# Attention with queries on partitions, woven between the matmul groups of the input projection

## What was changed

Phases A and B become one function, `mixer`, and phase C becomes `ffn`.

- Projection: the rotary halves are laid out so that one product serves both terms; 22 groups a tile for 26. It has three banks for six, and one bank for transposes.
- Attention: 512 jobs of four blocks. Queries are on the partitions of the scores. Per block PE makes one matmul of 256 columns (with q of one head, and zeros in the other head's 64 rows), VectorE adds the mask and keeps the minimum of the negated sum in one `tensor_tensor_reduce`, ScalarE takes the exponential with that value as its bias. PE transposes the result (two 128x128 per block), VectorE copies it to SBUF, and PE multiplies it by V, 65 columns at a time. ScalarE (group B) or VectorE (group A, with the division) copies the result out.
- The branches of group B are stored separately with their kept maxima, loaded again and joined on GpSimd and stored as `osc`.
- Order: a span's attention jobs stand between the matmul groups of tiles four later, 32 jobs to a tile, from tile 4 on. What is left runs after the projection.
- Casting of the later weights is on GpSimd. The loads of `Wo`, `Wg` and `Wu` are issued when the projection has ended.
- `ffn` has the same matmuls. Squares and scaling of the final norm are moved into the next round's first groups, and the front stages of the next round are spaced differently.

```diff
-NEG = -30000.0
-NCOLW = 2944
+NEG = -1.0e30
+NCOLW = 2432
...
-    usc = nc.dram_tensor("usc", [S, 16 * 65], F32, kind="Internal").ap()
+    usc = nc.dram_tensor("usc", [4, S, 396], F32, kind="Internal").ap()
+    osc = nc.dram_tensor("osc", [S, D], F32, kind="Internal").ap()
...
+        NXS, NMM, NO = 3, 3, 4
+        LT, LP = 2, 3
+        NG = 22
...
+        sps = [ps("sps%d" % i, [128, 2, 256]) for i in range(2)]
+        tpf = ps("tpf", [128, 512])
+        tpb = tpf[:].bitcast(BF16).rearrange("p (t k q) -> p t k q", t=4, k=2)
+        pv_full = ps("pv", [128, 512])
+        pv = pv_full[:, 0:260].rearrange("p (t d) -> p t d", t=4)
...
+        passes = []
+        for s in range(NSP):
+            for c in range(4):
+                passes.append(("B", s, c))
+            for c in range(4):
+                passes.append(("A", s, c))
+        jobs = []
+        first_of, ends = [], []
+        for p, (kind, s, c) in enumerate(passes):
+            first_of.append(len(jobs))
+            for br in ((0, 1, 2) if kind == "B" else (0,)):
+                for q in range(4):
+                    for h in range(2):
+                        jobs.append((p, kind, s, c, br, q, h))
...
+        def pe_scores(J):
+            p, kind, s, c, br, q, h = jobs[J]
+            dl, i = DILS[br], p % 2
+            if J == first_of[p]:
+                pe.wait_ge(d_q[i], nq[p])
+                pe.wait_ge(d_k[i], nk[p])
+            for pair in range(2):
+                if J >= 1:
+                    pe.wait_ge(s_max, 4 * (J - 1) + 2 * pair + 2)
+                for t in (2 * pair, 2 * pair + 1):
+                    off = unit_off(br, q, t)
+                    lhsT = at["qz"][i][h][:, off:off + dl * 127 + 1:dl]
+                    if has_prev(s, br, q, t):
+                        k0 = 2048 + off - 128 * dl
+                        ins = pe.matmul(sps[pair][:, t % 2, :], lhsT=lhsT,
+                                        rhs=at["kb"][i][:, k0:k0 + dl * 255 + 1:dl], start=True, stop=True)
+                    else:
+                        k0 = 2048 + off
+                        ins = pe.matmul(sps[pair][:, t % 2, 128:256], lhsT=lhsT,
+                                        rhs=at["kb"][i][:, k0:k0 + dl * 127 + 1:dl], start=True, stop=True)
+                ins.then_inc(s_sc, 1)
+        def pe_trans(J):
+            p, kind, s, c, br, q, h = jobs[J]
+            pe.wait_ge(s_exp, J + 1)
+            if J:
+                pe.wait_ge(s_cp, J)
+            for t in range(4):
+                for part in ((0, 1) if has_prev(s, br, q, t) else (1,)):
+                    ins = pe.transpose(out=tpb[:, t, part, :], in_=at["P"][J % 3][:, t, part * 128:(part + 1) * 128],
+                                       identity=idb_t[:])
+            ins.then_inc(s_tr, 1)
+
+        def pe_pv(J):
+            p, kind, s, c, br, q, h = jobs[J]
+            vg = J // 8
+            if J % 8 == 0:
+                pe.wait_ge(d_v[vg % 2], nv[vg])
+            pe.wait_ge(s_cp, J + 1)
+            if J and evA[J - 1]:
+                pe.wait_ge(s_eva, evA[J - 1])
+            if J and evB[J - 1]:
+                pe.wait_ge(s_evb, evB[J - 1])
+            for t in range(4):
+                parts = (0, 1) if has_prev(s, br, q, t) else (1,)
+                vi = v_index(br, q, t)
+                for part in parts:
+                    ins = pe.matmul(pv[:, t, :], lhsT=at["PT"][J % 2][:, t, part, :],
+                                    rhs=at["vt"][vg % 2][:, vi[part], 65 * h:65 * h + 65], start=(part == parts[0]),
+                                    stop=(part == 1))
+            ins.then_inc(s_pv, 1)
+
+        def pe_step(i):
+            if i < NJ:
+                pe_scores(i)
+            if 0 <= i - LT < NJ:
+                pe_trans(i - LT)
+            if 0 <= i - LP < NJ:
+                pe_pv(i - LP)
+
...
+        def dve_max(J):
+            p, kind, s, c, br, q, h = jobs[J]
+            vg = J // 8
+            if kind == "B" and J % 8 == 0:
+                dve.wait_ge(d_mk[vg % 2], nmk[vg])
+            if J >= 2:
+                dve.wait_ge(s_exp, J - 1)
+            if kind == "B" and h == 0 and pair_no[J // 2] >= 3:
+                n = pair_no[J // 2]
+                dve.wait_ge(d_us[n % 3], 16 * (n // 3))
+            mask = mkA[:, :] if kind == "A" else at["mk"][vg % 2][:, h, :]
+            for t in range(4):
+                if t % 2 == 0:
+                    dve.wait_ge(s_sc, 2 * J + t // 2 + 1)
+                lo = 0 if has_prev(s, br, q, t) else 128
+                dve.tensor_tensor_reduce(out=at["ssb"][J % 2][:, t, lo:256], in0=sps[t // 2][:, t % 2, lo:256],
+                                         in1=mask[:, lo:256], scale=-0.125 if kind == "A" else -1.0,
+                                         scalar=nsink_t[:, 2 * c + h:2 * c + h + 1] if kind == "A" else 3.0e38,
+                                         op0=ALU.add, op1=ALU.min, accum_out=neg_max(J, t)).then_inc(s_max, 1)
+
+        def dve_copy_pt(J):
+            dve.wait_ge(s_tr, J + 1)
+            if J >= 2:
+                dve.wait_ge(s_pv, J - 1)
+            dve.tensor_copy(out=at["PT"][J % 2][:].rearrange("p t k q -> p (t k q)"),
+                            in_=tpb[:].rearrange("p t k q -> p (t k q)")).then_inc(s_cp, 1)
+
+        def dve_finish_a(J):
...
+        def dve_step(i):
+            if i < NJ:
+                dve_max(i)
+            if 0 <= i - LT < NJ:
+                dve_copy_pt(i - LT)
+            J = i - LP
+            if 0 <= J < NJ and jobs[J][1] == "A":
+                dve_finish_a(J)
+            for what, jn in joins.get(i, []):
+                if what == "run":
+                    dve_join_min(jn)
+
+        def act_step(i):
+            if i < NJ:
+                p, kind, s, c, br, q, h = jobs[i]
+                if i >= 3:
+                    act.wait_ge(s_tr, i - 2)
+                for t in range(4):
+                    act.wait_ge(s_max, 4 * i + t + 1)
+                    lo = 0 if has_prev(s, br, q, t) else 128
+                    ins = act.activation(out=at["P"][i % 3][:, t, lo:256], in_=at["ssb"][i % 2][:, t, lo:256],
+                                         func=AF.Exp, scale=-1.0, bias=neg_max(i, t))
+                ins.then_inc(s_exp, 1)
+                if kind == "A":
+                    if evA[i] > 4:
+                        act.wait_ge(s_eva, evA[i] - 4)
+                    act.activation(out=at["wa"][i % 4][:], in_=at["nmA"][i % 4][:], func=AF.Exp, scale=1.0,
+                                   bias=sink_t[:, 2 * c + h:2 * c + h + 1]).then_inc(s_wa, 1)
+            J = i - LP
+            if 0 <= J < NJ and jobs[J][1] == "B":
+                act.wait_ge(s_pv, J + 1)
+                act.activation(out=at["usb"][pair_no[J // 2] % 3][:, :, jobs[J][6], 0:65], in_=pv, func=AF.Copy
...
+        FRONT = {0: ("x", 0), 4: ("t", 0), 5: ("x", 1), 9: ("t", 1), 10: ("x", 2), 14: ("t", 2), 15: ("x", 3),
+                 19: ("t", 3)}
+        events = [("x", 0), ("x", 1), ("t", 0), ("x", 2), ("t", 1), ("x", 3), ("t", 2), ("t", 3), ("prep", 0)]
+        wj = 0
+        step = 0
+        for T in range(NT):
+            for l in range(NG):
+                events.append(("g", NG * T + l))
+                if l in FRONT and T + 1 < NT:
+                    events.append((FRONT[l][0], 4 * (T + 1) + FRONT[l][1]))
+                if T >= 1 and l % 4 == 2 and wj < NJW:
+                    events.append(("w", wj))
+                    wj += 1
+                if INTERLEAVED and T >= 4:
+                    while step < 32 * (T - 4) + (32 * (l + 1)) // NG - 12:
+                        events.append(("a", step))
+                        step += 1
+        n_proj = len(events)
+        while step < NSTEP:
+            events.append(("a", step))
+            step += 1
+
+        def sp_program(part):
+            for what, n in part:
+                if what == "x":
+                    if n >= 1 and n + NXS - 1 < NTT:
+                        sp_load_x(n + NXS - 1)
+                elif what == "g":
...
+        def ffn_weights():
+
+            Wg = nc.alloc_sbuf_tensor("Wg", [128, 8, DFF], BF16, side="right")
+            Wu = nc.alloc_sbuf_tensor("Wu", [128, 8, DFF], BF16, side="right")
+            Wo = nc.alloc_sbuf_tensor("Wo", [128, 8, D], BF16, side="right")
+            return Wg, Wu, Wo
+
+        weights = ffn_weights()
...
+        sp.dma_start(out=weights[2][:], in_=wbf_o.rearrange("(k p) c -> p k c", p=128)).then_inc(d_w[0], 16)
+        for j, (W, src) in enumerate(((weights[0], wbf_g), (weights[1], wbf_u))):
+            for k0 in range(0, 8, 2):
+                rows = slice(k0 * 128, (k0 + 2) * 128)
+                sp.dma_start(out=W[:, k0:k0 + 2, :],
+                             in_=src[rows, :].rearrange("(k p) c -> p k c", p=128)).then_inc(d_w[1 + j], 16)
+        run(events[n_proj:])
...
-    after_phase(phase_a())
-    after_phase(phase_b())
-    phase_c()
+    done, weights, d_w = mixer()
```

(139 more changed lines are left out.)

1345 lines of the change are left out of this document (749 added, 596 removed), and 3 rows, old and new, of the table AHEAD.

## The program it belongs to

```python
h = rmsnorm(x, g_attn)
qa, ka, va, qb, kb, vb = split(h @ w_in + b_in)        # 8 / 2 / 2 and 8 / 8 / 8 heads of 64
# A: rotary positions, sliding window of 128, grouped K and V, one sink logit per head
oa = banded_attention(rope(qa), rope(ka), va, 127, sinks=sinks)
# B: three branches (window, dilation) = (128,1), (512,4), (2048,16), with a bias by distance
for window, dil in DILATED_BRANCHES:
    o, lse = banded_attention(sub(qb, dil), sub(kb, dil), sub(vb, dil), window // dil, bias=rel)
ob = sum(softmax(lses) * outs)
mixed = concatenate([rmsnorm(oa, g_out_a), rmsnorm(ob, g_out_b)])
x = x + mixed @ w_o
h = rmsnorm(x, g_ffn)
x = x + (silu(h @ w_gate) * (h @ w_up)) @ w_down       # hidden width 2816
y = rmsnorm(x, g_final)
```

## Baseline

| | |
|---|---|
| median of 3 runs | 5193.82 us (5185.23 to 5193.9) |
| profiled execution | 5181.28 us, span of its slowest core 5180.1 us |
| busy share of the span | PE 85%, VectorE 37%, ScalarE 31%, GpSimd 8% |
| PE on the chain that ended last | 71% of the span |
| DMA | 211,643 packets, 374.17 MB |

### One profiled run, no edit

One profiled execution on the slowest core, in us unless ns is written; L12 is line 12 of the kernel. 1 busy time (PEld: TensorE's weight loads), 2 busy tenths in 40 slices (PEclk: granted clock), 3 DMA queues, 4 the chain that ended last, 5 costly groups with the idle time before them and its releaser, 6 DMA issues.

```text
span 5180.1 us, 88512 instructions; the slowest of 8 cores (5150.8 to 5180.1 us)
## 1 busy us (share of the span) xinstructions
PE 4408.5 (85%) x31696; PEld 2986.9 (58%) x31696; DVE 1921.7 (37%) x3289; ACT 1601.6 (31%) x2938; POOL 389.4 (8%) x631
## 2 busy tenths in 40 slices
PE   3767777877879999899985999999999998999999
PEld 1333333455556676566764666666666666666666
DVE  2333333355655555455542322332232233223222
ACT  2222222143434444344432222222222222222222
POOL 0011101100010000000000000000000000000000
PEclk9888888955555555555557999999999999999999
DMA  5455444333242102222005110111011101101110
GB/s 182 141 179 177 149 124 119 95 84 85 67 128 59 36 24 59 71 59 59 18 17 189 50 50 30 46 50 50 26 50 50 38 37 50 50 29 46 50 44 23
DMA packets 211643, 374.17 MB, mean 72 GB/s; under 512 B 30096, under 2 KB 147472, under 8 KB 208144
## 3 DMA queue, kind: packets, MB, share of 16 engines
q1 hardware_dynamic: 211216, 368.49, 22.9%
HBM read 243.49 MB, written 124.94 MB: 71 GB/s over the span
## 4 chain that ended last, share of the span: by engine, by line
PE 71%; DMA 7%; DVE 7%; issue 6%; ACT 5%; SPq 2%; POOL 1%; ACTq 0%; DVEq 0%; POOLq 0%
PE pg L938 16%; PE acc L641 14%; PE pm L952 12%; PE mm L269 11%; PE sps L614 6%; PE pm L920 5%; PE sps L617 4%; DMA uin<-usc 3%; PE tpu L657 2%; DVE ssb L736 1%; PE tp L260 1%; DVE uin L1081 1%; DMA qkt<-ob 1%; ACT junk L297 1%; ACT accsb L711 1%
## 5 line engine op out<-in xcount | busy, mean ns | idle before, releaser
L736 DVE TENSOR_TENSOR ssb<-sps,masks 128x512 f32<-128x512 f32 x1024 | 706.2, 691 | 635.2 <-ACT pT L702 347.6
L702 ACT ACTIVATE pT<-ssb 128x512 bf16<-128x512 f32 x1024 | 644.3, 630 | 930.9 <-DVE ssb L736 723.6
L641 PE MATMUL acc<-pT,vt 128*65 128x32 bf16 (+1 forms) x6608 | 840.6, 300 | 93.1 <-ACT accsb L711 81.7
L938 PE MATMUL pg<-h2T,Wg 128*128 128x256 bf16 x5632 | 764.7, 281 | 149.0 <-DVE actT L1108 127.2
L938 PE MATMUL pg<-h2T,Wu 128*128 128x256 bf16 x5632 | 755.3, 279 | 0.0
L641 PEld LDWEIGHTS acc<-pT,vt 128*65 128x65 bf16 x6608 | 573.8, 167 | 290.4 <-issue 290.1
L938 PEld LDWEIGHTS pg<-h2T,Wg 128*128 128x128 bf16 x5632 | 559.1, 101 | 250.5 <-issue 157.0
L952 PE MATMUL pm<-Wd,actT 128*128 128x512 bf16 x2816 | 613.0, 379 | 0.0
L938 PEld LDWEIGHTS pg<-h2T,Wu 128*128 128x128 bf16 x5632 | 564.4, 100 | 77.1
L269 PE MATMUL mm<-hT,Wp 128*128 128x512 bf16 x2304 | 523.4, 391 | 0.0
L1012 ACT ACTIVATE sg<-pg 128x256 f32<-128x256 f32 x704 | 261.1, 381 | 805.3 <-PE pg L938 780.4
(11 more groups left out here) (67 smaller groups left out, 3141.9 us busy)
## 6 DMA issues: line engine op xcount, KB each, us to landing
usc<-usb SPq DMA_DIRECT2D x16, 2080.0 KB, 11.5
uin<-usc SPq DMA_DIRECT2D x64, 520.0 KB, 5.5
xt<-x SPq DMA_DIRECT2D x64, 512.0 KB, 3.7
x<-x SPq DMA_DIRECT2D x64, 512.0 KB, 6.2
y<-x SPq DMA_DIRECT2D x64, 512.0 KB, 2.9
qkt<-ob SPq DMA_DIRECT2D x208, 128.0 KB, 2.4
vt<-vsc SPq DMA_DIRECT2D x16, 1040.0 KB, 10.4
qt<-qkt SPq DMA_DIRECT2D x32, 512.0 KB, 11.4
```

The source lines that it names most:

```text
L641: ins = pe.matmul(acc[bank][0:65, c0:c0 + dl * (n - 1) + 1:dl], lhsT=vt[br][slot][:, vu, vh * 65:(vh + 1) * 65], rhs=pT[J % NPT][:, p0:p0 ...
L702: act.activation(out=pT[J % NPT][:], in_=ssb[J % NSS][:], func=AF.Exp, scale=pz["scale"]).then_inc(s_p, 1)
L736: dve.tensor_tensor(out=ssb[J % NSS][:].rearrange("p (u c) -> p u c", u=2), in0=sps[J % 2][:, :].rearrange("p (u c) -> p u c", u=2), in1=m ...
L938: ins = pe.matmul(pg[n % NPG][:, w, :], lhsT=W[:, k, f * 128:(f + 1) * 128], rhs=h2T[R % 2][:, k, :], start=(k == 0), stop=(k == 7))
```

## On the chip

The edit saved 6.0% of the run time.

The changed kernel is faster: ratio 0.940 to the kernel before, 95% interval 0.938 to 0.943, about 4,876 us for 5,190.

What follows compares the result with a forecast made beforehand. It took the woven stage as bound by VectorE when PE is warm and by PE when cold, at a changing clock. Opening 280, woven stage 1,740, tail 590 and FFN 2,340 sum to 4,950 us, range 4,620 to 5,600.

Steps and rivals of the forecast that it cites:

- attention end at 2,610 us: Mixer: the forecast's terms up to the end of attention, opening 280, woven stage 1,740 and tail 590 us.
- What follows attention at 2,340 us: After attention: the FFN keeps its matmuls, early weights remove most of a 60 us hole, boundary work moves a little; 2,340 us.
- The woven stage at 145 us a tile: Tiles 4 to 15: projection bursts warm the clock part of the time, narrow work and waits lose it; 1,740 us.
- the 280 us that the forecast gave the opening: Opening and tiles 0 to 3, before the weave: 70 + 4 x 52 us, with 22 groups a tile for 26.
- VectorE at 3.2 us a step as the floor: Attention step: four minima at 422 ns and a copy near 1.25 us, with waits 3.2 us; woven stage 1,440 us for VectorE alone.
- The tail of attention at 4.2 us a step: Attention left after the projection: some 140 steps at a low clock, 140 x 4.2 = 590 us.
- The strongest way to the other side: Woven stage stays at 1.2 GHz, PE saturated: 2,570 us for it, 5,820 in all; slower overall was given 0.35.
- the 4.5 that the forecast gave PE's work at the low clock: Attention step on PE: 4 matmuls, 8 transposes and 8 PV matmuls, some 2 us warm, about 4.5 us at 1.2 GHz.

## Review

### Why the time came out inside the forecast, and which of its steps failed

**Main cause.** The kernel became 6% faster because the FFN rounds became shorter, not because attention was woven into the projection. A round went from 75.1 to 66.1 us (2,403 and 2,116 us over 32), with the same matmuls. Before, the load of the attention output for the next round was issued behind two stores of y that waited for the round's last scaling, and VectorE needed it at once; PE then waited 127 us in 31 rounds, and over the FFN its granted clock averaged 0.95. With that one load moved ahead of the stores and nothing else changed, the kernel before took 5,014 us, its FFN 2,239. With the rest of the FFN's new order as well (the front stages of the next round spaced apart, the final norm moved) it took 4,924 us, ratio 0.951, its FFN 2,151. The changed kernel has 0.940, and 0.93 in a second job, where attention ended some 70 us earlier (at 2,625 to 2,660 us by core, for 2,694 to 2,728). Between the last two, 34 us are left in the FFN and 34 in the hole ahead of its first gate-up matmul (72 to 38 us). In its steady rounds PE has no idle time, at a clock of 1.00. The gain is larger than the waits: of the 9.0 us a round only 5.8 were the two waits of PE (127 and 59 us over 32), while PE's busy time for the same instructions fell from 2,209 to 2,109 us, 3.1 a round. The Trainium skill, "TensorE: Matmul & The Clock Gate", section "Loop structure matters more than you think", says that the loop nest decides whether matmuls stay warm, and that PE goes cold when a long wait stands ahead of each matmul, which then runs slower; the trace agrees in kind, by these 3.1 us a round and a clock of 0.95 before and 1.00 after, though here there were two short waits to a round.

**The forecast of 4,950 us, range 4,620 to 5,600, faster.** It held, with 4,876 us, but in part by luck: on the profiled core the FFN with its opening was 186 us shorter than forecast and the tail of attention 54 us shorter, and the woven stage 138 us longer. The forecast had attention end at 2,610 us, 95 us before the old kernel's 2,705; it ended at 2,694 to 2,728.

**What follows attention at 2,340 us, since the FFN keeps its matmuls: too long by 186 us, the largest miss.** It took 2,154 us: 38 for the hole ahead of the first gate-up matmul, which had been 72, and 2,116 for the FFN. The FFN was taken as the time it had taken before, less a little. The idle time of PE in front of the gate-up matmuls was in the profile, 127 us behind VectorE's activations, and the forecast did not ask what VectorE was standing for. The moved final norm, which looks like the point of the new order, is worth nothing in the changed kernel: put back at the end of its round it left the FFN at 2,117 us.

**The woven stage at 145 us a tile, for a clock that comes and goes: nearly the size, the wrong reason.** Counted from the 280 us that the forecast gave the opening, it ended after 1,878 us (at 2,158) where the sum had 1,740. The clock did come and go between its two levels, 0.78 on average, but it did not set the time. Attention steps with a join of the three branches in progress took 5.56 us, and with the join's arithmetic on GpSimd cut to one addition 4.48, and the whole kernel then took 4,581 us for 4,818 to 4,876. A join holds GpSimd for 13.8 us, 4.2 of them in one power of 24 columns and 1.6 in one of 8; the norm's root and the rotary sums of the projection stand behind it, and with them VectorE (263 + 72 us; 125 + 6 with the join cut) and PE. The sum had no term for the join, and its clock and its VectorE floor gave the size by chance.

**VectorE at 3.2 us a step as the floor: too slow.** Four biased minima follow each other every 0.345 us (they start at 1129.23, 1129.58 and 1129.92 us), not every 0.422, and the copy of 1024 columns took 0.69 us where 1.25 was scaled from a float32 row. The Trainium skill, "VectorE: DVE Perf Modes", section "Why PSUM operands drop a tier", has a PSUM source run at up to twice the rate in bf16 and at the single rate in float32; the trace agrees, with 0.69 us for 1024 bf16 columns copied and 0.69 us for 512 float32 columns added. By these two numbers VectorE's own work is about 2.1 us a step (4 x 0.345 + 0.69), and it was busy 966 of the 1,831 us of the woven stretch, so it was no bound by its work.

**The tail of attention at 4.2 us a step at the low clock: 536 us for 590.** At a clock of 0.59 a step took 3.6 us (400 over 112). Here VectorE waits for the transfers of the kept results (126 us in 44 waits) and once, 33 us, for a store of group A's output.

**The strongest way to the other side, the woven stage at 1.2 GHz throughout, 5,820 us, did not come.** The granted clock in it was 0.78. Even at 0.59 to 0.60, in the tail and in the attention with the weave undone, a step took 3.6 us and not the 4.5 that the forecast gave PE's work at the low clock.

**What the weave itself brought.** With all attention steps behind the projection the kernel took 4,881 us, against 4,820 us woven in the same job: 60 us, a sixth of what the changed kernel gained there. By itself the new attention is some 120 us longer than the old (1,788 us for 1,665), and the shorter projection makes up for it (866 for 986). The two stages share in-order queues, GpSimd's, VectorE's and the one DMA queue of SyncE, and a step that took 3.6 us in the tail took 4.3 woven without a join and 5.6 with one. The join's arithmetic accounts for 1.1 us of the last, by the run that cut it; how the rest divides between projection work and transfers was not taken apart.

### What to carry to other kernels

When PE idles behind an engine that is itself mostly idle, follow the chain two steps further before costing the rest: here it ended at the order of two DMA issues in one queue, and one moved line was worth some 165 us of 5,180, about half of what a large rewrite brought. Before weaving two stages, list what each puts into every in-order queue; a rare 14 us piece on a lightly used engine (27% busy) holds up the short instructions that the other stage needs from it. And take a stage that "keeps its matmuls" at its matmuls' time, with its idle time, and the lower clock that goes with it, as separate terms.

### What was not expected of the hardware

- The power on GpSimd costs by its columns: 4.17 us for 24, 1.64 us for 8, 0.55 us for 1, where a multiplication of 24 columns takes 0.24 us and one of 1536 takes 2.77.
- A row minimum with a bias over 256 PSUM columns takes 0.42 us and its accumulator read 0.08 us, and they follow each other every 0.345 us.
- The same program took 4,876 us in one job and 4,818 us in another; the FFN had 2,116 and 2,117 us, and the attention ahead of it, with many small transfers, differed by 34 us in the two profiles.
- In the old attention PE was busy 1,464 of 1,665 us and its granted clock was 0.50; in the woven stretch it was busy 1,208 of 1,831 us and the clock was 0.78.
